# A hybrid decoder layer: convolution loads one block ahead, FFN activation inside its own step

## What was changed

In the mixer, SyncE's queue loads `mixc[tb]` in block `tb` instead of `mixc[tb-1]`, with a wait for the last X of block `tb-2`. In the FFN, ScalarE and VectorE finish a step (SiLU, `act`) before they begin the next. `mod_h` is split: two scalings after `act` of the step of T, two after tap 2 of the next step. `read_down` moves from steps 3 and 4 (two and two) to steps 2, 3 and 4 (two, one and one), each after `act`. The two sums of squares go to two steps.

```diff
--- before.py
+++ after.py
@@ -1147,9 +1147,12 @@
                             if tb + 1 < NTB:
                                 load_qA(tb + 1)
                                 E.dma_start(out=ftab[(tb + 1) % 2][:], in_=ftab_d[tb + 1]).then_inc(s_ft[(tb + 1) % 2], 16)
+                            if tb < NTB:
+                                if tb > 1:
+                                    E.wait_ge(s_rel, t_fill("X", tb - 2, 7) + 1)
+                                E.dma_start(out=mixc[tb % 2][:], in_=mixc_s[:, :, tb * TB:(tb + 1) * TB].rearrange("c p t -> p c t")).then_inc(s_mixc[tb % 2], 16)
                             if tb > 0:
                                 v = tb - 1
-                                E.dma_start(out=mixc[v % 2][:], in_=mixc_s[:, :, v * TB:(v + 1) * TB].rearrange("c p t -> p c t")).then_inc(s_mixc[v % 2], 16)
                                 for ti in range(4 * v, 4 * v + 4):
                                     if ti < 4:
                                         E.wait_ge(s_wo, ti + 1)
@@ -1308,38 +1311,51 @@
 
                     @block.scalar
                     def _(E):
-                        def prep(fb):
+                        def square(fb, s):
                             i = fb % 3
                             E.wait_ge(s_x1[i], 16 * (fb // 3 + 1))
                             if fb > 1:
-                                E.wait_ge(s_ssq, NS * (fb - 1))
+                                E.wait_ge(s_ssq, NS * (fb - 2) + s + 1)
                                 E.wait_ge(s_rstd, fb - 1)
-                            for s in range(NS):
-                                E.activation(out=junk[:, s, :], in_=x1t[i][:, s, :], func=AF.Square, accum_out=ss[:, s:s + 1]).then_inc(s_ssq, 1)
-
-                        for k in range(NFB * NFF + 1):
+                            E.activation(out=junk[:, s, :], in_=x1t[i][:, s, :], func=AF.Square, accum_out=ss[:, s:s + 1]).then_inc(s_ssq, 1)
+
+                        for k in range(NFB * NFF):
                             fb, c = k // NFF, k % NFF
-                            if k < NFB * NFF:
-                                E.wait_ge(s_g, k + 1)
-                                if k >= 3:
-                                    E.wait_ge(s_t1, k - 2)
-                                E.activation(out=A0[k % 3][:], in_=ring[place["G", fb, c] % 4][:, 0:TBF], func=AF.Identity, scale=fw(0, c)).then_inc(s_A, 1)
-                            if k >= 1:
-                                E.wait_ge(s_t2, k)
-                                E.activation(out=tt[(k - 1) % 3][:], in_=tt[(k - 1) % 3][:], func=AF.Silu).then_inc(s_silu, 1)
-                            if c == sq_at(fb) and fb + 1 < NFB:
-                                prep(fb + 1)
+                            E.wait_ge(s_g, k + 1)
+                            if k >= 3:
+                                E.wait_ge(s_t1, k - 2)
+                            E.activation(out=A0[k % 3][:], in_=ring[place["G", fb, c] % 4][:, 0:TBF], func=AF.Identity, scale=fw(0, c)).then_inc(s_A, 1)
+                            E.wait_ge(s_t2, k + 1)
+                            E.activation(out=tt[k % 3][:], in_=tt[k % 3][:], func=AF.Silu).then_inc(s_silu, 1)
+                            if fb + 1 < NFB and 0 <= c - sq_at(fb) < NS:
+                                square(fb + 1, c - sq_at(fb))
 
                     @block.vector
                     def _(E):
-                        def mod_h(fb, i):
-                            E.wait_ge(s_tp, 2 * (fb - 1) + i + 1)
+                        def mod_h(fb, i, f):
+                            if f == 0:
+                                E.wait_ge(s_tp, 2 * (fb - 1) + i + 1)
                             b = ring[place["T", fb, i] % 4][:].bitcast(BF16).rearrange("p (f t) -> p f t", f=4)
-                            for f in range(4):
-                                fc = 4 * i + f
-                                d = E.tensor_scalar(out=hTs[fb % 2][:, fc, 2:TBF + 2], in0=b[:, f, :], scalar1=ab[:, 8 + fc:9 + fc], scalar2=mod[:, 8 + fc:9 + fc],
-                                                    op0=ALU.mult, op1=ALU.add)
-                            d.then_inc(s_hT, 1)
+                            fc = 4 * i + f
+                            d = E.tensor_scalar(out=hTs[fb % 2][:, fc, 2:TBF + 2], in0=b[:, f, :], scalar1=ab[:, 8 + fc:9 + fc], scalar2=mod[:, 8 + fc:9 + fc],
+                                                op0=ALU.mult, op1=ALU.add)
+                            if f == 3:
+                                d.then_inc(s_hT, 1)
+
+                        def between(fb, c):
+
+                            if fb + 1 < NFB and c - 1 in t_at(fb):
+                                mod_h(fb + 1, t_at(fb).index(c - 1), 2)
+                                mod_h(fb + 1, t_at(fb).index(c - 1), 3)
+
+                        def afterwards(fb, c):
+
+                            if fb + 1 < NFB and c in t_at(fb):
+                                mod_h(fb + 1, t_at(fb).index(c), 0)
+                                mod_h(fb + 1, t_at(fb).index(c), 1)
+                            if fb > 0:
+                                for i in {2: (0, 1), 3: (2,), 4: (3,)}.get(c, ()):
+                                    read_down(fb - 1, i)
 
                         def read_down(fb, i):
                             if i == 0:
@@ -1362,32 +1378,26 @@
 
                         E.wait_ge(s_sqo, 2 * NTB)
                         E.tensor_reduce(out=ssq[:], in_=sqo[:], axis=AX.X, op=ALU.add).then_inc(s_red, 1)
-                        for k in range(NFB * NFF + 1):
+                        for k in range(NFB * NFF):
                             fb, c = k // NFF, k % NFF
-                            if k < NFB * NFF:
-                                G = ring[place["G", fb, c] % 4]
-                                E.wait_ge(s_A, k + 1)
-                                E.scalar_tensor_tensor(out=tt[k % 3][:], in0=G[:, 1:TBF + 1], scalar=fw(1, c), in1=A0[k % 3][:], op0=ALU.mult, op1=ALU.add).then_inc(s_t1, 1)
-                                E.wait_ge(s_t1, k + 1)
-                                E.scalar_tensor_tensor(out=tt[k % 3][:], in0=G[:, 2:TBF + 2], scalar=fw(2, c), in1=tt[k % 3][:], op0=ALU.mult, op1=ALU.add).then_inc(s_t2, 1)
-                            if k >= 1:
-                                fp, cp = (k - 1) // NFF, (k - 1) % NFF
-                                E.wait_ge(s_silu, k)
-                                E.wait_ge(s_u, k)
-                                if k - 1 >= NA:
-                                    E.wait_ge(s_dn, k - NA)
-                                E.tensor_tensor(out=act[(k - 1) % NA][:], in0=ring[place["U", fp, cp] % 4][:, 0:TBF], in1=tt[(k - 1) % 3][:], op=ALU.mult).then_inc(s_actd, 1)
+                            G = ring[place["G", fb, c] % 4]
+                            E.wait_ge(s_A, k + 1)
+                            E.scalar_tensor_tensor(out=tt[k % 3][:], in0=G[:, 1:TBF + 1], scalar=fw(1, c), in1=A0[k % 3][:], op0=ALU.mult, op1=ALU.add).then_inc(s_t1, 1)
+                            E.wait_ge(s_t1, k + 1)
+                            E.scalar_tensor_tensor(out=tt[k % 3][:], in0=G[:, 2:TBF + 2], scalar=fw(2, c), in1=tt[k % 3][:], op0=ALU.mult, op1=ALU.add).then_inc(s_t2, 1)
                             if k == 1:
                                 E.wait_ge(s_rso, 2 * NTB)
                                 E.tensor_tensor(out=attnb[:, :, 256:512].rearrange("p s (h d) -> p s h d", h=4), in0=acc[(NTB - 1) % 2][:, :, 4:8, :],
                                                 in1=bc(rso[:].rearrange("p (s h) -> p s h", s=4), 64), op=ALU.mult).then_inc(s_out, 1)
+                            between(fb, c)
                             if fb == 0 and c in tail_at:
                                 tail(tail_at[c])
-                            if fb + 1 < NFB and c - 1 in t_at(fb):
-                                mod_h(fb + 1, t_at(fb).index(c - 1))
-                            if c in (3, 4) and fb > 0:
-                                read_down(fb - 1, 2 * c - 6)
-                                read_down(fb - 1, 2 * c - 5)
+                            E.wait_ge(s_silu, k + 1)
+                            E.wait_ge(s_u, k + 1)
+                            if k >= NA:
+                                E.wait_ge(s_dn, k + 1 - NA)
+                            E.tensor_tensor(out=act[k % NA][:], in0=ring[place["U", fb, c] % 4][:, 0:TBF], in1=tt[k % 3][:], op=ALU.mult).then_inc(s_actd, 1)
+                            afterwards(fb, c)
                         for i in range(4):
                             read_down(NFB - 1, i)
 
```

## The computation

```
h     = rms_norm(x)*(1+sc1)+sh1;  proj = h @ w_in
attn  = gates * (compressed + selected + window attention)      # 8 heads of 64
conv  = gate_b * causal_dwconv(gate_c * xin, conv_mix_w)        # 512 channels
mixed = concat(group_rms_norm(attn), group_rms_norm(conv))
x     = x + g1 * (mixed @ w_out)
h2    = rms_norm(x)*(1+sc2)+sh2
g_pre = causal_dwconv(h2 @ w_ffn_gate, conv_ffn_w)              # three taps, 2816 channels
x     = x + g2 * ((silu(g_pre) * (h2 @ w_ffn_up)) @ w_ffn_down)
```

## Baseline

| | |
|---|---|
| median of three timed runs | 2467.41 us (2467.27 to 2469.64) |
| profiled execution, device time | 2473.69 us |
| its span, slowest core (core 5) | 2472.1 us |
| spans of all eight cores | 2439.0 to 2472.1 us |

### Its profile

How to read it: one execution, slowest core, us unless ns; L and a number is a source line. 1 busy time by engine, 2 the same in 40 slices (tenths; PEclk the granted TensorE clock), 3 DMA queues, 4 the chain that set the end, 5 groups by cost and what they waited for, 6 DMA issues and landing times. The chain is left out here.

```text
span 2472.1 us, 55093 instructions; the slowest of 8 cores (2439.0 to 2472.1 us)
## 1 busy us (share of the span) xinstructions
PE 2192.4 (89%) x18771; PEld 1445.8 (58%) x18771; DVE 1184.8 (48%) x2733; ACT 1256.1 (51%) x1942; POOL 716.8 (29%) x642
## 2 busy tenths in 40 slices
PE   7899988977858888888888888999999999999998
PEld 7444444545535555555555556666666666666665
DVE  0376656445735444334331144555555555555554
ACT  1355544446648888888898922233323233333222
POOL 0543883034534323222221232111111111111111
PEclk9999999969979999999999999999999999999999
DMA  7941434338757212102040143000000000000000
GB/s 227 201 141 61 174 133 94 87 79 129 127 107 164 60 61 56 44 27 70 22 154 19 61 166 142 35 35 35 31 29 29 35 29 26 34 35 35 35 18 35
DMA packets 62779, 190.68 MB, mean 77 GB/s; under 512 B 10384, under 2 KB 34328, under 8 KB 59352
## 3 DMA queue, kind: packets, MB, share of 16 engines
q1 hardware_dynamic: 53168, 138.40, 16.6%
q0 software_dynamic: 9344, 48.77, 10.6%
HBM read 172.99 MB, written 61.60 MB: 95 GB/s over the span
## 5 line engine op out<-in xcount | busy, mean ns | idle before, releaser
L991 ACT ACTIVATE m_PT<-m_slot 128x1024 bf16<-128x1024 f32 (+2 forms) x768 | 723.4, 977 | 186.7 <-PE m_slot L890 63.7
L1326 ACT ACTIVATE f_A<-f_ring,pv 128x256 f32<-128x256 f32 x352 | 167.4, 475 | 723.5 <-PE f_ring L1291 723.5
L1370 DVE SCALAR_TENSOR_TENSOR f_t<-f_ring,pv,f_A 128x256 f32<-128x256 f32 x352 | 170.1, 483 | 453.5 <-ACT f_A L1326 453.5
L884 PE MATMUL m_slot<-m_qS,arena_k 128*128 128x512 bf16 (+3 forms) x1152 | 332.6, 363 | 61.3 <-ACT m_PT L991 47.0
L916 PEld LDWEIGHTS m_sum<-arena_w,m_PT 128*128 128x128 bf16 x5424 | 258.5, 99 | 137.7 <-issue 24.4
L916 PE MATMUL m_sum<-arena_w,m_PT 128*128 128x65 bf16 x5424 | 290.5, 195 | 18.2 <-DVE m_tmp L1038 13.0
L1097 POOL TENSOR_TENSOR mf_x1t<-mf_x1t,m_tmp 128x256 f32<-128x256 f32 x128 | 92.6, 724 | 346.5 <-DVE m_tmp L1038 346.4
L1372 DVE SCALAR_TENSOR_TENSOR f_t<-f_ring,pv,f_t 128x256 f32<-128x256 f32 x352 | 170.3, 484 | 38.9 <-DVE f_t L1370 2.8
L1413 POOL TENSOR_TENSOR mf_x1t<-mf_x1t,mf_tmpo 128x512 f32<-128x512 f32 x22 | 27.6, 1274 | 546.6 <-DVE mf_tmpo L1351 546.6
L423 PE MATMUL p_big<-p_hT,arena_q 128*128 128x512 bf16 x768 | 175.5, 379 | 0.0
L954 PE MATMUL m_sum<-mf_arena_t 128*128 128x512 bf16 x448 | 154.9, 387 | 23.1 <-DMA mf_arena_t<-mixc_scratch 21.5
(11 more groups left out here) (266 smaller groups left out, 3982.4 us busy)
## 6 DMA issues: line engine op xcount, KB each, us to landing
p_wr<-w_ada POOLq DMA_DIRECT2D x8, 2304.0 KB, 12.4
w_ffn_scratch<-w_ffn POOLq DMA_DIRECT2D x22, 768.0 KB, 11.4
arena_x<-x SPq DMA_DIRECT2D x32, 512.0 KB, 7.7
mf_arena_t<-x SPq DMA_DIRECT2D x32, 512.0 KB, 10.6
out<-mf_arena_t SPq DMA_DIRECT2D x32, 512.0 KB, 2.7
mf_x1t<-out SPq DMA_DIRECT2D x11, 1024.0 KB, 4.9
out<-mf_x1t SPq DMA_DIRECT2D x11, 1024.0 KB, 4.0
p_wr<-w_ada SPq DMA_DIRECT2D x4, 2048.0 KB, 12.6
```

Of the source, the lines that this page charges most:

```text
L884: m = E.matmul(out=o, lhsT=ksT[:, g, kt * 128:(kt + 1) * 128], rhs=qS[:, h, c0:c1], start=(i == 0), stop=not dg, skip_group_check=True)
L991: E.activation(out=PT[p % 3][:, 0:n], in_=slot[p % len(SLOTB)][:, 0:n], func=AF.Exp).then_inc(s_exp, 1)
L1326: E.activation(out=A0[k % 3][:], in_=ring[place["G", fb, c] % 4][:, 0:TBF], func=AF.Identity, scale=fw(0, c)).then_inc(s_A, 1)
L1370: E.scalar_tensor_tensor(out=tt[k % 3][:], in0=G[:, 1:TBF + 1], scalar=fw(1, c), in1=A0[k % 3][:], op0=ALU.mult, op1=ALU.add).then_inc(s_t ...
```

## On the chip

The kernel now needs 1.2% less time.

The changed kernel took 2441.86 us (median of 4 runs, 2433.47 to 2446.16), the kernel before 2468.52 us in the same comparison (4 runs, 2467.27 to 2470.54). The ratio is 0.9883, with a 95% interval of 0.9865 to 0.9900: 1.2% faster, 26.7 us between the medians, where 29.3 were forecast.

What follows compares the result with a forecast made beforehand. The slowest core bounds the time, and only TensorE's waits, for `act` in the FFN and `mixc` in the mixer, can go. Gains of 25.3 and 4 sum to 29.3 us: 2467.4 - 29.3 = 2438 us, range 2424 to 2453.

Steps and rivals of the forecast that it cites:

- Part 1, T: FFN steps with T: TensorE's waits for `act` go, U(12) waits 0.1; 1.22 us gained per T, 36.6 us in all.
- The lower bound of this part: Low end for the FFN's T steps: fourth scaling part 0.5 us later, each T keeping 0.6, 18 us in all.
- Part 2, the fourth read: FFN steps 2 to 5: serial chain delays the last `f_down` read; G(6) 0.75 us later per block, 11.3 us lost.
- The price of one handoff from one row each: FFN chain: tap 2 to SiLU 0.58 us, SiLU to `act` 0.65 us, each seen once in the last step.
- (a): Rival, FFN steps 2 to 5: the last `f_down` read does not bite, nothing lost there; 2427 us, chance 0.17.
- (c): Rival, FFN: the serial chain sets every step, ordinary steps over 2.64 us; slower, 2485 us, chance 0.05.
- FFN sum: Whole FFN: 36.6 us gained at T less 11.3 lost in steps 2 to 5, 25.3 gained; ends -4 and +39.6.
- Part 3, the mixer: Mixer: loading `mixc` a block ahead removes TensorE's wait; 4 us gained on the slowest core, ends 0 and 21.5.
- core 7 had 2468.7 with only 2.2 of this wait: Mixer step: core 7 would then set the end at 2466.5, so the slowest core gains 5.6 us in the profiled execution.
- (b): Rival, mixer: the `mixc` wait passes to the `x` tiles, core 5 keeps its 21.5 us; 2442 us, chance 0.13.
- GpSimd waiting some 20 us for `x` on the slowest core: Mixer sign that the forecast is wrong and (b) holds.
- the order of the queue: Mixer loads: descriptors are consumed in ring order, so `x` tiles queued behind `mixc` land no sooner.

Runs made afterwards that it cites:

- `act` first: Kernel before, with VectorE doing `act` of the previous step and the scaling of T ahead of the taps, SiLU still a step behind: ratio 0.9886.
- Reads between: Changed kernel with three of the four `f_down` reads moved ahead of `act` in steps 3 and 4, while VectorE waits for SiLU: ratio 0.9745.

## Review

### Why the prediction came out, step by step

**Part 1, T: right.** 1.22 us per T forecast and measured; U(12) late by 0.10 forecast, 0.11 measured. The experiment "`act` first" shows that two thirds of it (0.78 of 1.22) come from the order on VectorE alone. The lower bound of this part was mis-added: a fourth part later by 0.5 leaves each T 1.22 - 0.5 = 0.72, 22 us in all and not 18.

**Part 2, the fourth read: right.** The new stretch was forecast at 11.93 us and is 11.96 in the block shown, 12.02 in the mean over blocks and cores. The wait is 1.69 each (25.3 / 15), where 10.85 - 9.05 = 1.80 was worked out. The price of one handoff from one row each held (0.58 and 0.65 against 0.58 and 0.66), which is why rivals (a) and (c) fell: (a) needed a stretch under 11.2, (c) ordinary steps over 2.64, and the steps are 2.64 (1774.08 - 1771.44). The block pitch fell from 63.2 to 61.6 us in the mean over blocks 1 to 14 and all cores, 1.6 where 1.7 was forecast. "Reads between" shows the cause by taking it away.

**FFN sum: right to 2 us.** 25.3 forecast, 23.5 measured. The difference lies in the loss, forecast at 0.75 us a block from one block's rows. In the mean over 15 blocks and eight cores G(2) to G(6) was 11.15 us before and 12.02 after: 0.87 a block, 13.1 us in all. 36.6 - 13.1 = 23.5. The mean after holds block 11, with its longer wait and, on five cores, a fall of the clock, which the prediction did not have. The smaller terms nearly cancel; one of them is block 0, which gave 1.8 us instead of 2.4: its first X comes 15.0 us after the first G instead of 14.5.

**Part 3, the mixer: right size, wrong route.** 4 us were forecast and 5.7 [1.5 to 10] measured for the load alone. But the step "core 7 had 2468.7 with only 2.2 of this wait", by which core 7 would set the end, took for a floor what one execution had made ahead of the mixer. Core 7, then core 5, of the kernel before:

```profile
400.00:500.00 100.00, 98.62 (x487) 47.56 (x487) 50.76 (x88) 43.88 (x76) 8.55 (x14) 0.81 0.37 79
...
400.00:500.00 100.00, 93.64 (x641) 51.44 (x640) 49.60 (x90) 47.08 (x82) 9.21 (x14) 0.98 0.43 95
```

Between 400 and 500 us, in the projection, core 7 had a granted clock of 0.81, core 5 one of 0.98 (the column before the last two). Core 7 reached its first query load at 519.5 us; its mixer took 904.1, less than core 5's 918.4, and its FFN as long as the others'. After, its clock there was 0.98, its first query load came at 499.1 us, and core 7 ended at 2416.0, 15.9 ahead of the slowest. Had core 7 not been late in that execution, the slowest core would have had more to gain than 5.6. That the 4 came near to 5.7 is in part luck. Block 2 of the mixer, in which the wait was, took 106.3 to 110.8 us before on cores with it and 89.4 to 93.8 on the others; after, it took 85.8 to 93.6 on all. The load takes some 15 us from the cores that had the wait, and what differs between cores otherwise decides how much of that the slowest gets.

**The marker for rival (b) was a bad one.** "GpSimd waiting some 20 us for `x` on the slowest core" did appear: 20.5 us on core 2, the slowest, 25.5 in two waits on core 5, 28.3 in two on core 6. Yet (b)'s price did not, since no core kept its 21.5 us. TensorE needs `mixc` at once, and GpSimd's additions only when their buffers run out: cores with about 20 us of this wait in block 2 (1, 2, 5) took 93.3 to 93.6 us there, those with little or none (3, 4, 7) 85.8 to 89.0. So the new wait costs at most some 6 us, a third of its length; whether it costs even that is not shown, as core 0 took 92.7 us with only 4.5 of it. A wait marks a rival only when its engine is the one that sets the stage.

In block 2 `mixc` landed first and the four `x` tiles behind it in the order of issue, on every core before and after; on core 2 after, they landed at 700.3, 701.5, 702.8, 704.1 and 705.3 us. This agrees with the order of the queue that the prediction took from the Trainium skill, "DMA: Bandwidth & Descriptors", section "Queues, rings and completion order". The order decided where the wait went, not what it cost.

**The time.** 2438 forecast, 2441.86 measured; the range held it. The profiled execution, forecast at 2443, took 2433.47; a single execution of this kernel lies anywhere in 13 us.

### What to carry to other kernels

Work out the cyclic order of an in-order engine from start-to-start times, with each handoff as a term of its own: here two rows of 0.58 and 0.65 us gave the loss of each block to 0.12 us, while the gain at T had 1.5 us to spare on them. When a step is made serial, put the engine's independent work into the gap in which it waits for the other engine's answer, not behind the answer; that alone was worth more (31.6 us) than the change. Before moving two stages, try the one-engine reordering: it may give all that the larger move gives.

### What was unexpected in the hardware

- A stop of TensorE of 2.20 and 0.22 us inside an otherwise full FFN block was followed, in 5 blocks of 15, by some 4 us at a granted clock of 0.57, costing 1.63 us each. In the changed kernel no stop of 1.66 us was followed by a fall. Its one stop of 2.01 us, in block 11, was, on cores 1, 3, 4, 6 and 7, where that block took 1.65 us more; on cores 0, 2 and 5 the same stop left the clock at 1.00. What decides it is not shown. The stop and the 4 us behind it on core 1, then the same stop and the 4 us behind it on core 2:

```profile
2126.17 1.24 PE L1258 MATMUL f_down<-arena_q,f_act 128*128 128x512 bf16 x5 [2.01 <-DVE mf_sqo L1367]
2127.00:2131.00 4.00, 4.00 (x20) 2.66 (x19) 1.73 (x4) 2.03 (x5) 2.00 (x4) 0.57 0.64 255
...
2128.13 1.24 PE L1258 MATMUL f_down<-arena_q,f_act 128*128 128x512 bf16 x5 [2.01 <-DVE mf_sqo L1367]
2129.00:2133.00 4.00, 4.00 (x29) 2.70 (x28) 1.68 (x4) 2.23 (x5) 2.01 (x4) 1.00 0.66 261
```

- A 512 KB load issued between 640 and 664 us took 12.6 to 39.6 us on cores 0 to 3 with six or seven casts of 768 KB issued between 630 and 700 us, and 7.8 to 10.6 us with four.
